# Sample attention: probabilities times values in plain float32, a small matmul per head in four bands of output rows

## Chip, cores and metric

The kernel runs on one core of a Trainium2 chip. Its time is that of one execution on the device, in microseconds (us), lower is better. Matmuls run on TensorE (PE in the profile), elementwise work on VectorE (DVE), ScalarE (ACT) and GpSimd (POOL); SyncE (SP) issues most DMAs.

## What is computed

One layer of a decoder step in float32, for a prompt of 512 tokens and for 64 sample tokens (8 sequences of 8 tokens, each with a past of 2048 keys in 16 pages of 128). An input projection feeds a pooling mixer and an attention over the keys that an indexer picks; then come an output projection and a gated feed-forward. The change is in the attention of the sample tokens:

```python
def attend(q, kg, vg, valid):
    s = jnp.einsum('bqhd,bqkhd->bqhk', q, kg, preferred_element_type=jnp.float32) * (HEAD_DIM ** -0.5)
    s = jnp.where(valid[:, :, None, :], s, NEG)
    p = jax.nn.softmax(s, axis=-1).astype(vg.dtype)
    return jnp.einsum('bqhk,bqkhd->bqhd', p, vg)
...
    kg = jnp.where(in_past, cache_k[layer, phys, off], k[bi, nidx])
    vg = jnp.where(in_past, cache_v[layer, phys, off], v[bi, nidx])
    return attend(q, kg, vg, valid).reshape(B, T, ATTN_WIDTH)
```

There are 8 heads of 128, so 64 rows (head, token) for each sequence. `cache_k` and `cache_v` hold pages of 128 keys x 8 heads x 128, 0.52 MB each.

## The kernel before

Float32 products are made from two float32r numbers, a high half (the rounded value, made by ScalarE) and a low half (the rest, made by VectorE or GpSimd). A product is high x high + high x low + low x high. The kernel is written engine by engine, with semaphores; each engine runs its own instructions in the order of the code.

The sample attention reads all 2048 keys of a sequence and hides those that were not picked by a large negative mask. `sequence(b, keys, values, ahead)` exists on TensorE, ScalarE and VectorE. One call scores the keys of sequence b and multiplies the values of sequence b-1 by their probabilities. It is called for b = 0 with keys alone, for b = 1 to 7 with both, and for b = 8 with values alone. Inside, c runs over 8 chunks of two pages:

- `k_turn(b, n)` on TensorE transposes the 8 heads of key page n (L1084), ScalarE makes the high half `kth` from PSUM, VectorE the low half `ktl` (L2026).
- `k_score(b, c)` multiplies them by the queries `qhl` (L1110, L1113) and adds the mask (L1107). VectorE copies the scores into `prob` (L2042 to L2046, function `scores`).
- `exponent(b)` on ScalarE makes exp(score - maximum) in `prob` and its sum in `small[:, 130]`.
- `p_turn(b, g)` on TensorE turns `prob` page by page, in three groups of 6, 6 and 5 (L1120 the first of a group, L1121 the others). ScalarE and VectorE make halves in `pt` (128 keys x 16 pages x high 64, low 64) and `ptn`, that of the new keys.
- `value_high` on ScalarE (L1512) makes the high half of each value page from `vpage`, a ring of four pages; the low half is made by GpSimd for even pages (L779) and by VectorE for odd ones (L2032).
- `pv(b, n)` on TensorE multiplies page n: weights are the 128 columns `pt[:, n, :]` (both halves of the 64 rows), the moving data 512 columns of the value's high half (L1159); then 64 weight columns with the low half (L1161); twice, for four heads each. All 64 rows meet all 8 heads, and only the diagonal blocks are of use. Banks 6 and 7 hold the sums. Page 16 stands for the new keys (L1158, L1159 with `vnh`, `vnl`).
- ScalarE scales the lower 64 rows by the inverse sum (L1565), VectorE adds the upper ones (L2098) in `orow`, `o_turn(b)` turns them (L1120, L1121), and the diagonal blocks are copied out.

SyncE loads `kpage` (ring of 4) and `vpage` (ring of 4) in the order of `load_pages`; a value page waits for the low half made four pages before. In the last pass SyncE also loads the pooling weights, the pooled rows `dback` and the first output weights. The pool projection (L1227) follows, then the output projection (L819).

## Time and profile before

| | us |
|---|---|
| median of 3 runs | 3282.69 |
| lowest, highest | 3278.5, 3285.51 |
| profiled execution | 3278.27 |
| its span | 3276.6 |
| matmul busy | 3106.6 (95%) |
| VectorE, ScalarE, GpSimd busy | 2000.6, 1088.2, 520.8 |
| DMA moved | 421.37 MB, mean 129 GB/s |

The span runs from the first to the last instruction. A MATMUL record lasts from its start until its result is out, about 0.27 us for 128 moving columns, while the next can start much earlier: what a matmul costs in a dense row is the distance of starts, not the duration. A row of the timeline that merges several records gives the start of the first and the time until the end of the last. Idle time of an engine stands in brackets, with what ended it.

### The profile page before, as it was taken

The numbers are of one execution on the slowest core, as the hardware profiler recorded it, in microseconds if no ns is written. First come the engines' busy times: TensorE is split into PE (matmuls) and PEld (weight loads), VectorE is DVE, ScalarE is ACT, GpSimd is POOL, SyncE is SP. The second block draws the span as 40 slices with busy tenths as digits, with TensorE's granted clock in tenths as the row PEclk, the third lists the DMA queues.
The fourth block names the chain that finished last, engine by engine and source line by source line (L and its number), as shares of the span: only waits on it lengthen the run. The fifth ranks groups of instructions, "written<-read, shape, count | busy, mean of one in ns | idle before, by whom it ended". The sixth has DMA issues, their size and how long they took to land.

```text
span 3276.6 us, 56129 instructions
## 1 busy us (share of the span) xinstructions
PE 3106.6 (95%) x22085; PEld 2918.5 (89%) x22085; DVE 2000.6 (61%) x2441; ACT 1088.2 (33%) x1372; POOL 520.8 (16%) x215
## 2 busy tenths in 40 slices
PE   7999999999899999789969999999999989999998
PEld 6997399999677777579969999999999989999997
DVE  4655288796688787731377777777777753233234
ACT  4222222111455665532243333333333332122122
POOL 4323323333013232343300000000000000000000
PEclk8999999999999999889979999999999999999999
DMA  6222323332177787763213323323323343333322
GB/s 211 70 71 65 103 79 99 99 89 83 64 263 278 260 301 260 256 196 95 80 66 118 118 91 117 110 91 117 117 91 117 110 167 112 108 98 109 99 80 85
DMA packets 396132, 421.37 MB, mean 129 GB/s; under 512 B 11896, under 2 KB 347113, under 8 KB 393505
## 3 DMA queue, kind: packets, MB, share of 16 engines
q1 hardware_dynamic: 381669, 408.18, 39.1%
q10 hardware_dynamic: 12292, 7.33, 0.7%
q0 software_dynamic: 2048, 4.20, 0.5%
q8 instruction: 80, 1.31, 0.2%
q14 instruction: 43, 0.35, 0.0%
HBM read 384.83 MB, written 35.06 MB: 128 GB/s over the span
## 4 chain that ended last, share of the span: by engine, by line
PE 62%; issue 25%; POOL 7%; DVE 3%; DMA 2%; SPq 0%; ACT 0%; POOLq 0%; DVEq 0%; ACTq 0%
PE PS L1278 29%; PE PS L1306 17%; PE PS L819 13%; POOL vlow L779 4%; POOL wl L736 2%; PE PS L888 1%; POOL HL L743 1%; DMA raw<-in_w_in 0%; DVE MC L2274 0%; DMA vpage<-in_cache_v 0%; DMA hraw_b<-h_keep 0%; PE PS L961 0%; PE PS L948 0%; DVE X L2249 0%; PE PS L1227 0%
## 5 line engine op out<-in xcount | busy, mean ns | idle before, releaser
L1278 PE MATMUL PS<-MC,hl 128*128 128x288 f32 x7392 | 991.2, 297 | 23.1 <-DVE MC L2274 10.0
L1278 PEld LDWEIGHTS PS<-MC,hl 128*128 128x128 f32 x7392 | 989.6, 190 | 24.6 <-issue 14.6
L1306 PE MATMUL PS<-GHL,w2hl 128*128 128x288 f32 x4224 | 565.8, 297 | 13.7 <-DVE GHL L2346 13.7
L1306 PEld LDWEIGHTS PS<-GHL,w2hl 128*128 128x128 f32 x4224 | 565.2, 189 | 14.2 <-DVE GHL L2346 14.2
L819 PE MATMUL PS<-HH,wh 128*128 128x288 f32 (+1 forms) x2112 | 462.8, 301 | 14.5 <-DVE HL L1803 4.6
L819 PE MATMUL PS<-HH,wl 128*128 128x288 f32 (+1 forms) x2112 | 453.6, 297 | 0.0
L819 PE MATMUL PS<-HL,wh 128*128 128x288 f32 (+1 forms) x2112 | 453.6, 297 | 0.0
L1609 ACT ACTIVATE hl<-fraw 128x1024 fp32r<-128x1024 f32 x264 | 280.0, 1061 | 483.7 <-PE PS L1278 351.0
L2175 DVE TENSOR_TENSOR hl<-fraw,hl 128x1024 fp32r<-128x1024 f32 x264 | 330.5, 1252 | 125.0 <-ACT hl L1609 120.9
L736 POOL TENSOR_TENSOR wl<-raw,wh 128x2048 fp32r<-128x2048 f32 x66 | 303.9, 4605 | 603.1 <-ACT wh L1332 603.1
L819 PEld LDWEIGHTS PS<-HH,wh 128*128 128x128 f32 (+1 forms) x2112 | 339.2, 188 | 25.6 <-POOL wl L736 8.4
L819 PEld LDWEIGHTS PS<-HL,wh 128*128 128x128 f32 (+1 forms) x2112 | 338.9, 188 | 1.7
L819 PEld LDWEIGHTS PS<-HH,wl 128*128 128x128 f32 (+1 forms) x2112 | 338.9, 188 | 1.6
L1332 ACT ACTIVATE wh<-raw 128x2048 fp32r<-128x2048 f32 x67 | 128.4, 1917 | 572.1 <-PE PS L819 566.5
L2373 DVE TENSOR_TENSOR X<-X,PS 128x576 f32<-128x576 f32 x64 | 48.2, 753 | 331.8 <-PE PS L1306 331.8
L1705 ACT ACTIVATE w2hl<-w2raw 128x1408 fp32r<-128x1408 f32 x64 | 88.5, 1384 | 433.0 <-PE PS L1306 428.9
L779 POOL TENSOR_TENSOR vlow<-vpage,vhigh 128x1024 fp32r<-128x1024 f32 x64 | 153.7, 2401 | 444.0 <-ACT vhigh L1512 444.0
L2026 DVE TENSOR_TENSOR ktl<-PS,kth 128x1024 fp32r<-128x1024 f32 x128 | 150.7, 1212 | 38.5 <-ACT kth L1497 38.5
L1512 ACT ACTIVATE vhigh<-vpage 128x1024 fp32r<-128x1024 f32 x128 | 129.5, 1052 | 123.6 <-PE PS L1161 108.5
L2032 DVE TENSOR_TENSOR vlow<-vpage,vhigh 128x1024 fp32r<-128x1024 f32 x64 | 138.6, 2166 | 16.2 <-ACT vhigh L1512 15.8
L1084 PE MATMUL PS<-cst,kpage 128*128 128x128 f32 x1024 | 134.1, 284 | 10.3 <-DVE ktl L2026 8.2
L1084 PEld LDWEIGHTS PS<-cst,kpage 128*128 128x128 f32 x1024 | 119.3, 146 | 24.6 <-issue 12.5
(227 smaller groups left out, 3282.6 us busy)
## 6 DMA issues: line engine op xcount, KB each, us to landing
kpage<-in_cache_k SPq DMA_DIRECT2D x128, 512.0 KB, 5.2
vpage<-in_cache_v SPq DMA_DIRECT2D x128, 512.0 KB, 4.8
raw<-in_w_in SPq DMA_DIRECT2D x50, 1024.0 KB, 5.7
fraw<-in_w_gate SPq DMA_DIRECT2D x22, 2048.0 KB, 8.0
fraw<-in_w_up SPq DMA_DIRECT2D x22, 2048.0 KB, 8.1
w2raw<-in_w_down SPq DMA_DIRECT2D x64, 704.0 KB, 4.8
raw<-in_w_out SPq DMA_DIRECT2D x16, 1024.0 KB, 5.9
h_keep<-sg SPq DMA_DIRECT2D x22, 576.0 KB, 2.8
```

The lines of the kernel that those rows point to most:

```text
L736: nc.gpsimd.tensor_tensor(wl[:, parity, :], raw[:, parity, :], wh[:, parity, :].bitcast(F32), ALU.subtract).then_inc(low_ready, 1)
L779: nc.gpsimd.tensor_tensor(low, vpage[:, n % 4, :], high.bitcast(F32), ALU.subtract).then_inc(v_low[0], 1)
L819: last = nc.tensor.matmul(out[:, n, :], w[:, parity, a:b], h[:, k, n * HALF:(n + 1) * HALF], start=(k == 0 and w is wh and h is HH), stop= ...
L1084: last = nc.tensor.transpose(PS[:, 2 * j + h // 4, (h % 4) * P:(h % 4 + 1) * P], kpage[:, n % 4, h * HD:(h + 1) * HD], ident)
L1278: last = nc.tensor.matmul(out, weights[:, w, k * P:(k + 1) * P], MC[i][:, h, k, :], start=(i in (0, 1, 3, 4) and k == 0 and w + h == 0), s ...
L1306: last = nc.tensor.matmul(pair(t)[:, n, :], w2hl[t % 2][:, w, f * P:(f + 1) * P], GHL[q % 2][:, h, f, n * HALF:(n + 1) * HALF], start=(f = ...
L1332: nc.scalar.activation(wh[:, parity, :], raw[:, parity, :], ACT.Copy).then_inc(high_ready, 1)
L1512: nc.scalar.activation(value_halves(n, last)[0], vpage[:, n % 4, :], ACT.Copy).then_inc(v_high, 1)
L1609: nc.scalar.activation(blocked(buffer_of(pp, uu, i)[:, 0, :]), weight_of(j, i), ACT.Copy).then_inc(f_high, 1)
L2026: v.tensor_tensor(ktl[place], PS[:, 2 * (n % 2):2 * (n % 2) + 2, :].rearrange("p a (h k) -> p (a h) k", h=4), kth[place].bitcast(F32), ALU ...
L2032: v.tensor_tensor(low, vpage[:, n % 4, :], high.bitcast(F32), ALU.subtract).then_inc(v_low[1], 1)
L2175: v.tensor_tensor(blocked(b[:, 1, :]), weight_of(uu % 2, i), blocked(b[:, 0, :]).bitcast(F32), ALU.subtract).then_inc(f_low, 1)
```

## The change

The value halves `vhigh`, `vlow`, `vnh`, `vnl` and the work that makes them are gone from ScalarE, VectorE and GpSimd. `vpage` is a ring of eight pages and TensorE reads it directly, as plain float32; a page's buffer is free when its matmuls are done (`v_used`). `pt` holds the probabilities once, in float32, with the new keys as page 16. `p_turn` multiplies `prob` by `inv_diag`, a 64x64 diagonal of inverse sums that VectorE makes in `inverse(b)`, so that the turned probabilities are already divided. `pv` runs one matmul per head: 8 weight columns (the head's tokens), 128 moving columns (the head's values), the output in rows 0, 32, 64 or 96 onward of bank 6 (heads 0 to 3) or 7 (heads 4 to 7). ScalarE copies both banks into `orow`, and `o_turn` transposes two blocks. Not shown: semaphore names, and the waits of the last pass, where the pooling weights' high half waits for value page 9 and that of the output weights for page 11.

```diff
-        vpage = in_w("vpage", [P, 4, NH * HD])
-        vhigh = in_w("vhigh", [P, 2, NH * HD], F32R)
-        vlow = in_w("vlow", [P, 2, NH * HD], F32R)
-
-        in_a = Place(OFF_A + KT * NT * 4)
-        vhigh2 = in_a("vhigh2", [P, 2, NH * HD], F32R)
-        vlow2 = in_a("vlow2", [P, 2, NH * HD], F32R)
+        vpage = in_w("vpage", [P, VRING, NH * HD])
...
-        orow = in_m2("orow", [NS, NH * HD])
+        orow = in_m2("orow", [P, 2, HD])
...
-        vnh = in_m("vnh", [NS, NH * HD], F32R)
-        vnl = in_m("vnl", [NS, NH * HD], F32R)
-
-        pt = in_m("pt", [P, NPG, 2 * NS], F32R)
+        vraw = in_m("vraw", [NS, NH * HD])
+        pt = in_m("pt", [P, NPG + 1, NS])
...
-                if not (isinstance(b, int) and b == 1 and n < 4):
-
-                    sp.wait_ge(v_low[n % 2], b * (NPG // 2) + (n // 2 - 1 - NPG // 2))
-                page(b - 1, n, vpage, cache_v, v_in)
+                if not (isinstance(b, int) and b == 1 and n < VRING):
+
+                    sp.wait_ge(v_used, b * NPG + (n + 1 - VRING - NPG))
+                page(b - 1, n, vpage, VRING, cache_v, v_in)
...
                 for n in range(n0, n1):
                     w = PAGE if n < NPG else NS
-                    last = turn_rows(n == n0, PS[0:w, 5, (n - n0) * NS:(n - n0 + 1) * NS],
-                                     prob[:, n * PAGE:n * PAGE + w])
+                    last = nc.tensor.matmul(PS[0:w, 5, (n - n0) * NS:(n - n0 + 1) * NS],
+                                            prob[:, n * PAGE:n * PAGE + w], inv_diag[:, :], start=True, stop=True)
                 last.then_inc(pt_turned, 1)
 
             def pv(b, n):
 
                 for g in range(3):
                     if n == GROUPS[g][0]:
-                        pe.wait_ge(pt_low, b * 3 + (g - 2))
+                        pe.wait_ge(pt_copied, b * 3 + (g - 2))
                 if n == 0:
 
                     pe.wait_ge(out_read, b)
-                if n == GROUPS[2][0]:
-                    pe.wait_ge(ptn_low, b)
                 if n < NPG:
-                    pe.wait_ge(v_low[n % 2], b * (NPG // 2) + (n // 2 + 1 - NPG // 2))
-                    vh, vl = value_halves(n, is_number(b, DB))
-                    p = pt[:, n, :]
+                    if n == NPG - 1:
+                        pe.wait_ge(ptn_copied, b)
+                    pe.wait_ge(v_in[n % VRING], b * (2 * 16) + (16 * (n // VRING + 1) - 2 * 16))
+                    rows, values = P, vpage[:, n % VRING, :]
                 else:
-                    pe.wait_ge(vn_low, 1)
-                    p, vh, vl = ptn[:, :], vnh, vnl
-
+                    rows, values = NS, vraw
+
+                for h in range(NH):
+                    band = h % 4 * 32
+                    last = nc.tensor.matmul(PS[band:band + DT, 6 + h // 4, 0:HD], pt[0:rows, n, h * DT:(h + 1) * DT],
+                                            values[0:rows, h * HD:(h + 1) * HD], start=(n == 0), stop=(n == NPG))
+                last.then_inc(v_used if n < NPG else s_out, 1)
+
+            def o_turn(b):
+
+                pe.wait_ge(ptn_copied, b)
+                pe.wait_ge(o_ready, b)
                 for a in range(2):
-                    cols = slice(a * 512, (a + 1) * 512)
-                    if n == NPG:
-                        nc.tensor.matmul(PS[0:NS, 6 + a, :], p[:, 0:NS], vl[:, cols], start=False, stop=False)
-                    last = nc.tensor.matmul(PS[:, 6 + a, :], p, vh[:, cols], start=(n == 0), stop=(n == NPG))
-                    if n < NPG:
-                        last = nc.tensor.matmul(PS[0:NS, 6 + a, :], p[:, 0:NS], vl[:, cols], start=False, stop=False)
-                last.then_inc(v_used if n < NPG else s_out, 1)
-
-            def o_turn(b):
-
-                pe.wait_ge(pt_low, b * 3)
-                pe.wait_ge(ptn_low, b)
-                pe.wait_ge(o_ready, b)
-                for h in range(NH):
-                    last = turn_rows(h == 0, PS[:, 5, h * NS:(h + 1) * NS], orow[:, h * HD:(h + 1) * HD])
+                    last = nc.tensor.transpose(PS[:, 5, a * P:(a + 1) * P], orow[:, a, :], ident)
                 last.then_inc(o_turned, 1)
...
-            def value_high(b, n):
-                act.wait_ge(v_in[n % 4], b * (4 * NPG) + (16 * (n // 4 + 1) - 4 * NPG))
...
-                nc.scalar.activation(value_halves(n, last)[0], vpage[:, n % 4, :], ACT.Copy).then_inc(v_high, 1)
...
-            def prob_high(b, g):
+            def prob_copy(b, g):
                 act.wait_ge(pt_turned, b * 3 + (g - 2))
                 if g == 0:
 
                     act.wait_ge(out_read, b)
                 n0, n1 = GROUPS[g][0], min(GROUPS[g][1], NPG)
-                nc.scalar.activation(pt[:, n0:n1, 0:NS],
+                nc.scalar.activation(pt[:, n0:n1, :],
                                      PS[:, 5, 0:(n1 - n0) * NS].rearrange("p (n r) -> p n r", r=NS), ACT.Copy
-                                     ).then_inc(pt_high, 1)
+                                     ).then_inc(pt_copied, 1)
                 if g == 2:
-                    nc.scalar.activation(ptn[:, 0:NS], PS[0:NS, 5, (n1 - n0) * NS:(n1 - n0 + 1) * NS], ACT.Copy
-                                         ).then_inc(ptn_high, 1)
+                    nc.scalar.activation(pt[0:NS, NPG, :], PS[0:NS, 5, (n1 - n0) * NS:(n1 - n0 + 1) * NS], ACT.Copy
+                                         ).then_inc(ptn_copied, 1)
...
-                    act.wait_ge(s_inv, 2 * b)
                     act.wait_ge(s_out, b)
-                    nc.scalar.activation(orow[:, :], PS[NS:2 * NS, 6:8, :].rearrange("p a n -> p (a n)"), ACT.Copy,
-                                         scale=small[NS:2 * NS, 131:132]).then_inc(low_out, 1)
+                    nc.scalar.activation(orow[:, :, :], PS[:, 6:8, 0:HD], ACT.Copy).then_inc(o_ready, 1)
...
-            def value_low(b, n):
-                dve.wait_ge(v_high, b * NPG + (n + 1 - NPG))
-                high, low = value_halves(n, is_number(b, DB))
-                v.tensor_tensor(low, vpage[:, n % 4, :], high.bitcast(F32), ALU.subtract).then_inc(v_low[1], 1)
...
+            def inverse(b):
+                dve.wait_ge(s_exp, b)
+                v.reciprocal(small[0:NS, 131:132], small[0:NS, 130:131]).then_inc(s_inv, 1)
+                dve.wait_ge(s_inv, b)
+                v.tensor_scalar(inv_diag[:, :], ident[0:NS, 0:NS], small[0:NS, 131:132], None, ALU.mult
+                                ).then_inc(inv_spread, 1)
...
-                    v.reciprocal(small[NS:2 * NS, 131:132], small[0:NS, 130:131]).then_inc(s_inv, 1)
-                    v.reciprocal(small[0:NS, 131:132], small[0:NS, 130:131]).then_inc(s_inv, 1)
-                    dve.wait_ge(s_inv, 2 * b)
-                    dve.wait_ge(low_out, b)
-                    v.scalar_tensor_tensor(out=orow[:, :], in0=PS[0:NS, 6:8, :].rearrange("p a n -> p (a n)"),
-                                           scalar=small[0:NS, 131:132], in1=orow[:, :], op0=ALU.mult, op1=ALU.add
-                                           ).then_inc(o_ready, 1)
                 if ahead:
```

The engines' queues change in these places (names as in the lists above; row numbers count within a kernel). TensorE, the pass that stands in the loop, the end of a score block and the value block of pages 0 and 1, before:

```order
1531 L1108 MATMUL PS<-ktl,qhl 64x256
1532 L1110 MATMUL PS<-kth,qhl 128x256
1533 L1148 ISA
1534 L1159 MATMUL PS<-vhigh,pt 128x512
1535 L1161 MATMUL PS<-vlow,pt 64x512
1536 L1159 MATMUL PS<-vhigh,pt 128x512
1537 L1161 MATMUL PS<-vlow,pt 64x512
1538 L1159 MATMUL PS<-vhigh,pt 128x512
1539 L1161 MATMUL PS<-vlow,pt 64x512
1540 L1159 MATMUL PS<-vhigh,pt 128x512
1541 L1161 MATMUL PS<-vlow,pt 64x512
1542 L1082 REGISTER_ALU
```

and in the changed kernel:

```order
1530 L1084 MATMUL PS<-kth,qhl 128x256
1531 L1117 ISA
1532 L1124 MATMUL PS<-vpage,pt 8x128 x16
1533 L1056 REGISTER_ALU
1534 L1058 MATMUL PS<-cst,kpage 128x128 x8
```

Eight matmuls of 512 moving columns for two pages have become sixteen of 128, at the same place of the queue. TensorE, the first two groups of turned probabilities, before:

```order
1505 L1120 MATMUL PS<-cst,prob 128x64
1506 L1121 MATMUL PS<-cst,prob 128x64 x5
1507 L1079 REGISTER_ALU
1508 L1082 REGISTER_ALU
1509 L1084 MATMUL PS<-cst,kpage 128x128 x8
1510 L1082 REGISTER_ALU
1511 L1084 MATMUL PS<-cst,kpage 128x128 x8
1512 L1129 ISA
1513 L1120 MATMUL PS<-cst,prob 128x64
1514 L1121 MATMUL PS<-cst,prob 128x64 x5
```

and in the changed kernel:

```order
1505 L1102 MATMUL PS<-inv_diag,prob 128x64 x6
1506 L1053 REGISTER_ALU
1507 L1056 REGISTER_ALU
1508 L1058 MATMUL PS<-cst,kpage 128x128 x8
1509 L1056 REGISTER_ALU
1510 L1058 MATMUL PS<-cst,kpage 128x128 x8
1511 L1098 ISA
1512 L1102 MATMUL PS<-inv_diag,prob 128x64 x6
```

Their place is the same; L1121 was a transpose, and L1102 is a product by a diagonal. VectorE, chunk 2, before (`ktl` low halves of keys, `pt` low halves of probabilities, `prob` scores, `vlow` a low half of values):

```order
703 L2026 TENSOR_TENSOR ktl<-PS,kth 128x8x128
704 L2024 REGISTER_ALU
705 L2026 TENSOR_TENSOR ktl<-PS,kth 128x8x128
706 L2056 REGISTER_ALU
707 L2060 TENSOR_TENSOR pt<-PS,pt 128x6x64
708 L2036 REGISTER_ALU
709 L2042 COPY prob<-PS 64x256
710 L2044 TENSOR_TENSOR prob<-PS,prob 64x256
711 L2046 TENSOR_REDUCE small<-prob 64x1
712 L2030 REGISTER_ALU
713 L2032 TENSOR_TENSOR vlow<-vpage,vhigh 128x1024
```

and in the changed kernel:

```order
701 L1967 TENSOR_TENSOR ktl<-PS,kth 128x8x128
702 L1965 REGISTER_ALU
703 L1967 TENSOR_TENSOR ktl<-PS,kth 128x8x128
704 L1972 REGISTER_ALU
705 L1978 COPY prob<-PS 64x256
706 L1980 TENSOR_TENSOR prob<-PS,prob 64x256
707 L1982 TENSOR_REDUCE small<-prob 64x1
```

Between two score copies only the two key halves are left.

## Rows read from the trace of the kernel before

**Rows 1.** Windows: stretch, length, busy us of each engine, clock, DMA share, GB/s.

```profile
1003.00:1063.00 60.00, 55.56 (x388) 44.52 (x389) 50.35 (x64) 35.84 (x41) 19.04 (x8) 1.00 0.80 281
1063.00:1126.00 63.00, 58.80 (x379) 47.07 (x378) 50.47 (x67) 35.89 (x41) 19.03 (x8) 0.92 0.76 275
...
944.20:1366.20 422.00, 391.37 (x2623) 315.29 (x2622) 348.02 (x440) 248.70 (x284) 133.22 (x56) 0.97 0.79 276
1366.20:1420.40 54.20, 31.89 (x106) 18.84 (x106) 29.16 (x29) 29.38 (x34) 26.13 (x10) 0.66 0.56 197
```

**Rows 2.** Timeline of TensorE, one chunk: start, us, line, out<-in, shape, count.

```profile
1016.91 1.91 PE L1084 MATMUL PS<-cst,kpage 128*128 128x128 f32 x16
1018.57 0.36 PE L1110 MATMUL PS<-kth,qhl 128*128 128x256 f32 x1
...
1020.93 0.39 PE L1159 MATMUL PS<-vhigh,pt 128*128 128x512 f32 x1
1021.16 0.39 PE L1161 MATMUL PS<-vlow,pt 128*64 128x512 f32 x1
...
1022.85 0.43 PE L1120 MATMUL PS<-cst,prob 64*128 64x64 f32 x2
```

**Rows 3.** Timeline of TensorE, end of a pass.

```profile
1052.52 1.04 PE L1084 MATMUL PS<-cst,kpage 128*128 128x128 f32 x8
1055.20 0.50 PE L1159 MATMUL PS<-vhigh,pt 128*128 128x512 f32 x1 [1.65 <-POOL vlow L779]
...
1057.14 0.50 PE L1159 MATMUL PS<-vhigh,pt 128*128 128x512 f32 x1 [0.75 <-DVE vlow L2032]
```

**Rows 4.** Waits of TensorE from 944 to 1366: us, times, longest.

```profile
PE PS L1159 <- POOL vlow L779: 13.3, 7, 2.7
PE PS L1110 <- DVE prob L2044: 5.4, 7, 1.3
```

**Rows 5.** DMA queue from 1015 to 1050: packets, MB, share of 16 engines.

```profile
q1 hardware_dynamic: 3159, 11.54, 93.1%
```

**Rows 6.** Timeline of TensorE, plain float32 matmuls of the prompt's attention.

```profile
863.30 1.16 PE L1069 MATMUL PS<-pxt,vprompt 128*128 128x128 f32 x8
```

**Rows 7.** Timeline of TensorE, a score block with three weight shapes.

```profile
1014.21 0.28 PE L1110 MATMUL PS<-kth,qhl 128*128 128x256 f32 x1
1014.32 0.28 PE L1113 MATMUL PS<-ktl,qhl 128*64 128x256 f32 x1
1014.53 0.33 PE L1107 MATMUL PS<-maskS,pick 64*64 64x256 f32 x1
```

**Rows 8.** Timeline of TensorE, turned probabilities of groups 0 and 1.

```profile
1008.53 0.43 PE L1120 MATMUL PS<-cst,prob 64*128 64x64 f32 x2
1008.80 0.47 PE L1121 MATMUL PS<-cst,prob 64*128 64x64 f32 x5
1009.87 2.22 PE L1084 MATMUL PS<-cst,kpage 128*128 128x128 f32 x16 [0.59 <-DVE ktl L2026]
1012.02 0.43 PE L1120 MATMUL PS<-cst,prob 64*128 64x64 f32 x2
...
1012.70 0.38 PE L1110 MATMUL PS<-kth,qhl 128*128 128x256 f32 x1
```

**Rows 9.** The page's groups, low halves on GpSimd: busy us, mean ns, idle.

```profile
L779 POOL TENSOR_TENSOR vlow<-vpage,vhigh 128x1024 fp32r<-128x1024 f32 x64 | 153.7, 2401 | 444.0 <-ACT vhigh L1512 444.0
```

**Rows 10.** Timeline of TensorE, weights with 16 columns.

```profile
67.86 0.43 PE L819 MATMUL PS<-HH,wl 128*16 128x288 f32 x2
```

**Rows 11.** Timeline of TensorE, end of the last pass.

```profile
1414.59 0.39 PE L1159 MATMUL PS<-vnh,ptn 64*128 64x512 f32 x1
1419.11 0.65 PE L1120 MATMUL PS<-cst,orow 64*128 64x64 f32 x2 [4.12 <-DVE orow L2098]
...
1420.44 0.85 PE L1227 MATMUL PS<-DH,wh 128*128 128x288 f32 x2
```

**Rows 12.** Timeline, first keys of the stage.

```profile
906.24 3.65 PE L1084 MATMUL PS<-cst,kpage 128*128 128x128 f32 x16 [4.83 <-DVE ktl L2026]
```

110 lines of the change are left out of this document (30 added, 80 removed).

## The prediction

> **What bounds the kernel now.** I read the windows by stage first, then the timeline of TensorE through one pass of the batch loop, then the waits of TensorE, then the DMA queue of the same stretch. The stage that the change touches runs from 899 to 1420 us. It has one pass that only turns and scores keys (batch 0), seven passes that score the keys of batch b and multiply the values of batch b-1, and one last pass with values alone. The seven take 422.0 us, 60.3 each, and TensorE is busy for 391.4 of them [rows 1]. A chunk in the middle of a pass is four blocks end to end: sixteen key transposes from 1016.91, a score block from 1018.57, two value pages from 1020.93 to the next start at 1022.85 [rows 2]. That is 1.66 + 2.36 + 1.92 us, with no idle time that a wait causes. So in the middle of a pass TensorE's own instructions are the bound, and whatever VectorE, ScalarE and GpSimd do is cover. The value pages cost 0.23 us per 512-column matmul, four per page, 0.92 us a page.
>
> TensorE does wait at the end of a pass. There page 14 starts 2.68 us after the start of the eight transposes ahead of it, which need 0.9, and page 15 starts 1.94 us after page 14 where 0.92 is usual: both wait for the low halves of the values [rows 3]. Over the seven passes the waits for low halves on GpSimd are 13.3 us and those for DVE's copies of scores 5.4 [rows 4]. Two kinds of pass follow: one of about 59.2 us at clock 1.00, and one of 63 at 0.92 [rows 1]: in the second the clock fell to 1.2 GHz after TensorE had stood idle at that end of pass. The DMA queue is the next limit: in the middle of a pass 11.54 MB move in 35 us with the 16 engines 93.1% taken [rows 5], so about 354 GB/s is all there is. A pass moves 32 pages of 0.524 MB, 16.8 MB, so no pass can be shorter than 47 us.
>
> **The change part by part.** All sums are against the profiled execution, 3278.3 us, with a span of 3276.6. The median of the three runs is 4.4 us above it, and I add that at the end.
>
> 1. **Value matmuls.** A page had four matmuls with 512 moving columns; now it has eight in plain float32, with 8 weight columns and 128 moving columns, each head's output in the next of four 32-row bands. Plain float32 of 128 moving columns is in the trace: eight records of such products take 1.16 us, of which the last record is 0.28, so starts are 0.126 apart on average with the pauses between two units in it, and each matmul is two records [rows 6]. I take 0.112 for a record in a dense row, which is what a float32r matmul of 256 columns keeps [rows 7], and twice 128 columns is what a record streams. One after another, a page is 8 x 0.224 = 1.79 us. If matmuls in different bands ran wholly beside each other four at a time, it would be 0.45. Between these stands this: the two records of one head use the same band and have to follow each other, records start in order, but the first record of the next head goes to another band and can start beside the second of this one. Then a head costs one record, 0.112, and a page 0.90. Nothing in this trace uses a second band, so all three are open. I take 0.90, since in-order starts forbid 0.45, and the change goes to consecutive heads in consecutive bands, so 1.79 needs the array to serve one band at a time. In its own sentences: the Trainium skill, "TensorE: Matmul & The Clock Gate", Part 3, states that matmuls in different column groups run concurrently, and that three of them measured 2.38 times as fast; by that factor a page would be an estimated 0.75 us. No run here shows it yet.
>    A change of array shape can cost. From 128x64 to 64x64 weights the next start is 0.21 us away instead of 0.11; between 128x128 and 128x64 it is 0.11 either way [rows 7]. Our matmuls change the number of columns, not of rows, so the nearest row says nothing is lost. I take 0.05 per change, sixteen changes a pass: 0.8. The Trainium skill, "TensorEngine Tiling (Array Packing)", Key Properties, says that changing the tiling mode drains TensorE; these rows show no drain where columns alone change, and one of about 0.1 us where rows do. By the rule sixteen changes would cost 1.6 us instead of 0.8, an estimate.
>    Sum for a pass: 17 pages (the last is that of the new keys) x (0.90 - 0.92) + 0.8 = +0.5 us. Bounds: 17 x (0.45 - 0.92) = -8.0 and 17 x (1.79 - 0.92) + 1.6 = +16.4.
> 2. **Turning the probabilities.** They are multiplied by a diagonal of inverse sums instead of transposed, so each of the 17 is two records. The one non-transposed turn of each group now takes 0.27 us to the next start (8.53 to 8.80); a group of six takes 0.68 (12.02 to 12.70) [rows 8]. Six plain ones are 1.62. Group 1 pays 0.94 and group 2 0.74. Group 0 is followed by key transposes that start at 1009.87 because they wait for VectorE; it began at 1008.53 [rows 8], so 1.34 of its 1.62 us are covered: +0.1 with the pause behind it. Sum +1.8, between 1.2 (two records at 0.11 throughout) and 2.6 (no cover).
>    VectorE gets a reciprocal and a 64x64 product before the first key of chunk 1. It has to wait for the exponential there, but ScalarE makes that key's high half behind the same exponential and takes 1 us for it, which covers the 0.4 us.
> 3. **Output rows.** The two big products on ScalarE and VectorE become one copy, and nine turning records become two transposes: -0.5.
> 4. **Value halves gone.** GpSimd's 2.4 us for every even page vanish [rows 9], and VectorE's for every odd one. In the middle they were cover. At the end of a pass they were the wait: 2.68 - 0.9 and 1.94 - 0.92 give -2.8. The DVE score copies stand in VectorE's queue behind a low half: -0.7 of the 0.8 per pass. Without this idle time the clock has no cause to fall: the mean pass is 60.3 and the undisturbed 59.2, -1.0. What is late next is the DMA, at 47 us, or the exponential at the start of a pass; neither ends last.
>    Narrow weights might themselves let the clock fall. The last two of the matmuls with 16 weight columns take 0.43 us together [rows 10], 0.30 of it one matmul's duration, so they are 0.13 apart, the full rate for 288 columns after many more of their kind; that speaks against it.
>    Per pass: +0.5 + 1.8 - 0.5 - 2.8 - 0.7 - 1.0 = -2.7, or 57.6 us. Seven passes: -19.
> 5. **Last pass.** From 1366 to 1420 TensorE is busy for 31.9 us of 54.2 at clock 0.66; the DMA share is 0.56 [rows 1]. Every page went DMA, ScalarE, GpSimd or VectorE, then TensorE, and the halves limited how many could be on their way. With eight buffers pages 0 to 7 are there when the first probability is. Pages 8 to 15 and 1.05 MB of output weights, 5.2 MB, follow from about 1377: 15 us at 354 GB/s, landing until about 1396. Two pages, the copy and the turns end it at 1399. Before, the last value matmul began at 1414.59, the turns waited 4.12 us for VectorE's sum of rows and began at 1419.11, and the pool projection began at 1420.44 [rows 11]. Its low half needs 1.9 + 4.5 us after page 9 and is ready by then. -21, between -10 and -25.
> 6. **Start of the stage.** The first key halves waited for the halves of the new values, and TensorE for them, 4.83 us in all [rows 12]. VectorE saves 1.2 us and ScalarE's queue is free: -2.
>
> Sum: -19 - 21 - 2 = -42, so 3236 for the profiled execution, and with the 4.4 us to the median about **3240**.
>
> **The rivals.** *A: one band at a time (slower).* Page 1.79 us. A pass gets 17 x 0.89 = 15.1 more than forecast, 72.7 us; seven are +87. The last pass is bound by TensorE: 1376 + 17 x 1.79 + turns gives 1410, -10. With -2 that is +75: 3358. It decides from 0.15 us a head: 119 pages in seven passes, with 12 us lost in the last, use up the 42 at 0.32 us more per page, 1.22 instead of 0.90. For it speaks that every plain float32 product of the trace is served one at a time, and that each occupies two records; against it that the bands share no output rows and no weights. *B: bands wholly independent (faster still).* A page 0.45, the pass 50 by TensorE, but so near the 47 us of DMA that I take 51: -65, last pass -22, start -2: 3194. The Trainium skill's page "TensorE: Matmul & The Clock Gate" would come nearer to this: with the estimated 0.75 us a page the time would be an estimated 3222. Against it stands the order of starts. *C: the clock falls under 8-column weights.* Half rate in the value blocks doubles 0.90 and costs as much as A, more with the keys: 3370 or above; the 16-column rows speak against it. *D: the trade is even.* Pages near 1.2 us, from pauses between a head's records: within the measurement.
>
> **How the numbers follow.** Forecast 0.50, on its own 3218 to 3262 (page 0.80 to 1.05, last pass -10 to -25). A 0.33, 3335 to 3375. B 0.10. C 0.04, D 0.03. About 0.2% is what a measurement of this kernel can tell from no change. Faster: 0.48 of the forecast's 0.50, and B, 0.58. Within 0.2%: 0.05. Slower: 0.37. The range has to take in A; I leave out B, C and the far end of A: 3205 to 3368.
>
> **What would show it.** Starts of the value matmuls' records: 0.11 per head is the forecast, 0.22 is A, 0.06 is B. Chunk of 5.9 us and pass of 58 against 7.6 and 73. No wait of TensorE longer than 1 us at the end of a pass, and clock near 1.00 through the seven. Probability turns of 1.6 us per group of six. Pool projection starting near 20 us earlier relative to the last pass's start. The forecast is wrong first of all if two bands cannot work at once, and next if the DMA queue, already 93% taken, lets TensorE wait for pages.

## The result and the profile after

The changed kernel takes 3179.9 us (median of 4 runs, 3178.8 to 3180.7), the kernel before 3280.6 (4 runs, 3276.4 to 3285.5). The ratio is 0.970, 95% interval 0.968 to 0.972: 3.0% faster. The profiled execution has a span of 3177.9 us against 3276.6, 98.7 less.

Windows of the changed kernel: start of the stage, the seven passes, the last pass, and 35 us in the middle of a pass.

```profile
899.40:941.70 42.30, 37.81 (x298) 34.51 (x298) 33.62 (x49) 18.48 (x21) 0.00 (x0) 0.96 0.68 228
941.70:1289.20 347.50, 339.69 (x4107) 292.88 (x4106) 213.62 (x348) 137.90 (x172) 0.00 (x0) 1.00 0.91 336
1289.20:1322.60 33.40, 23.47 (x312) 16.31 (x312) 6.84 (x16) 12.51 (x18) 5.13 (x2) 0.58 0.96 342
1000.00:1035.00 35.00, 34.65 (x416) 29.93 (x414) 22.33 (x32) 12.29 (x15) 0.00 (x0) 1.00 0.97 366
```

The seven passes went from 422.0 us [rows 1] to 347.5, 49.6 each. A pass in the middle takes 50.0 us; the last of the seven, which turns no keys ahead, is shorter. Most of the gain is there: start of the stage -3 (44.7 to 41.7 us, counted from its first key transposes, at 899.45 before and 900.02 after), seven passes -74.5, last pass -20.8 (54.2 to 33.4), all the rest -0.3. The clock is 1.00 through the passes where it was 0.97, TensorE is busy for 97.8% of them, and the DMA share has risen from 0.79 to 0.91.

Timeline of TensorE in the changed kernel, one chunk, as in [rows 2]: start, us, line, shape, count.

```profile
1066.04 1.06 PE L1124 MATMUL PS<-vpage,pt 128*8 128x128 f32 x32
1067.03 1.97 PE L1058 MATMUL PS<-cst,kpage 128*128 128x128 f32 x16
1068.75 0.36 PE L1084 MATMUL PS<-kth,qhl 128*128 128x256 f32 x1
...
1071.20 1.06 PE L1124 MATMUL PS<-vpage,pt 128*8 128x128 f32 x32
```

The two value pages take 0.99 us to the next start, where they took 1.83 to 1.92. The first and the last of the 32 records start 1.06 - 0.28 = 0.78 us apart (one record is 0.273 us long, which the records of these groups average), so a group of four takes 0.11 us; within a group the trace has the four starts 6 to 7 ns apart. A page, four such groups, takes 0.44 us. The chunk is 5.16 us long instead of 5.94. The other thing to see is small: keys take 1.72 us where they took 1.66, scores 2.45 where they took 2.36 and the value block 0.99 where 8 x 0.11 is 0.88. I put that down to the changes of array shape; runs 5 and 11 vary their number.

End of a pass, the same timeline, as in [rows 3]:

```profile
1086.41 1.09 PE L1058 MATMUL PS<-cst,kpage 128*128 128x128 f32 x8
1087.44 1.06 PE L1124 MATMUL PS<-vpage,pt 128*8 128x128 f32 x32
1088.43 0.62 PE L1124 MATMUL PS<-vraw,pt 64*8 64x128 f32 x16
1088.98 1.09 PE L1058 MATMUL PS<-cst,kpage 128*128 128x128 f32 x8
```

What took 2.68 and then 4.15 us takes 1.03 and 1.54. All that TensorE waits for in the seven passes, as in [rows 4]: us, times, longest.

```profile
PE PS L1084 <- DVE qhl L1955: 5.1, 7, 0.9
PE PS L1084 <- DVE prob L1980: 2.5, 7, 0.4
PE PS L1058 <- DVE ktl L1967: 0.2, 1, 0.2
```

The DMA queue from 1000 to 1035 us, as in [rows 5], and the turned probabilities, as in [rows 8]:

```profile
q1 hardware_dynamic: 3513, 12.79, 96.9%
```

```profile
1046.96 1.55 PE L1102 MATMUL PS<-inv_diag,prob 64*128 64x64 f32 x12
1048.44 2.09 PE L1058 MATMUL PS<-cst,kpage 128*128 128x128 f32 x16
1050.46 1.55 PE L1102 MATMUL PS<-inv_diag,prob 64*128 64x64 f32 x12
1051.94 0.39 PE L1084 MATMUL PS<-kth,qhl 128*128 128x256 f32 x1
```

A group of six costs 1.48 us to the next start, where group 0 cost 1.34 and group 1 0.68. Last, the end of the last pass, as in [rows 11]:

```profile
1319.72 1.04 PE L1124 MATMUL PS<-vpage,pt 128*8 128x128 f32 x16 [0.39 <-DMA vpage<-in_cache_v]
1320.69 1.04 PE L1124 MATMUL PS<-vraw,pt 64*8 64x128 f32 x16
1322.32 0.66 PE L1133 MATMUL PS<-cst,orow 128*128 128x128 f32 x2 [0.60 <-ACT orow L1512]
1322.63 0.59 PE L1191 MATMUL PS<-DH,wh 128*128 128x288 f32 x1
```

The last pass is bound by the DMA queue (share 0.96): its pages take 0.97 us at half clock and TensorE still waits for data.

Where a pass went: TensorE's time by kind of work, each start counted to the next, mean of six passes (1002.93 to 1366.18 before, 991.44 to 1289.18 after). A wait counts to the work ahead of it, so most of the -1.87 of the key transposes is the old wait for page 14's low half.

```
                      before   after
values                 18.83    8.88   -9.95
key transposes         16.74   14.87   -1.87
scores                 21.54   21.31   -0.23
turned probabilities    2.46    4.28   +1.82
output rows             0.97    0.27   -0.70
pass, us               60.5    49.6   -10.9
```

### The profile page after: what moved, and what is told of

It reads as the page before. It is cut to its first block, busy times and chain, and to the rows that moved or that the text cites. A ratio compares the mean times of both kernels' runs of the same rounds, so it can differ in the third digit from the quotient of the medians.

```text
span 3177.9 us, 58915 instructions
## 1 busy us (share of the span) xinstructions
PE 3046.1 (96%) x23773; PEld 2892.7 (91%) x23773; DVE 1843.1 (58%) x2336; ACT 959.6 (30%) x1243; POOL 367.2 (12%) x151
## 4 chain that ended last, share of the span: by engine, by line
PE 80%; DVE 4%; issue 1%; DMA 1%; ACT 1%; SPq 0%; DVEq 0%; ACTq 0%
PE PS L1242 30%; PE PS L793 19%; PE PS L1270 18%; PE PS L1058 3%; PE PS L1084 2%; PE PS L1124 2%; PE PS L1087 1%; PE PS L1102 1%; PE PS L1043 1%; DVE ktl L1967 1%; ACT kth L1461 1%; PE PS L1022 0%; DVE MC L2189 0%; PE PS L1082 0%; PE PS L1081 0%
## 5 line engine op out<-in xcount | busy, mean ns | idle before, releaser
L1461 ACT ACTIVATE kth<-PS 128x1024 fp32r<-128x1024 f32 x128 | 125.0, 1022 | 174.5 <-PE PS L1058 174.4
L1084 PE MATMUL PS<-kth,qhl 128*128 128x256 f32 x512 | 132.1, 291 | 8.9 <-DVE qhl L1955 5.1
L2266 DVE TENSOR_TENSOR w2hl<-w2raw,w2hl 128x1408 fp32r<-128x1408 f32 x64 | 104.1, 1626 | 45.5 <-ACT w2hl L1646 45.5
L1058 PEld LDWEIGHTS PS<-cst,kpage 128*128 128x128 f32 x1024 | 111.8, 142 | 15.2 <-issue 12.3
```

What stands on the lines that cost most here:

```text
L1058: last = nc.tensor.transpose(PS[:, 2 * j + h // 4, (h % 4) * P:(h % 4 + 1) * P], kpage[:, n % 4, h * HD:(h + 1) * HD], ident)
L1084: last = nc.tensor.matmul(PS[:, 4, 0:w], qhl[:, h * P:(h + 1) * P], kh[:, h, :], start=(h == 0), stop=(h == NH - 1))
L1461: nc.scalar.activation(kth[:, c % 2, :, (n % 2) * PAGE:(n % 2 + 1) * PAGE], PS[:, 2 * (n % 2):2 * (n % 2) + 2, :].rearrange("p a (h k) -> ...
L2266: v.tensor_tensor(w2hl[t % 2][:, 1, :], w2raw[:, t % 2, :], w2hl[t % 2][:, 0, :].bitcast(F32), ALU.subtract).then_inc(f_low, 1)
```

## The experiments

My theory after the result: the forecast's sum is right except for the price of a page, because bands work side by side for both records of a head, and each record waits only for its own band. Rivals: the price hangs on the order in which the bands are served; or the page was not the cause, and the ring of eight buffers was.

**1. One band.** All heads write rows 0 to 7, so that the sums of different heads are mixed.

```
-                    band = h % 4 * 32
-   ... matmul(PS[band:band + DT, 6 + h // 4, 0:HD], ..., start=(n == 0), stop=(n == NPG))
+   ... matmul(PS[0:DT, 6 + h // 4, 0:HD], ..., start=(n == 0 and h % 4 == 0), stop=(n == NPG and h % 4 == 3))
```

> The changed kernel with all eight heads of a page in one band: every output goes to rows 0 to 7, heads 0 to 3 summed into bank 6 and 4 to 7 into bank 7, so the sample attention's sums are mixed; count, shapes and order of the matmuls are unchanged. Theory 'a band is a queue of its own' (a record starts as soon as its band is free): all records share a band, a page costs 16 x 0.11 = 1.79 us, a middle chunk 1.72 + 2.45 + 3.6 = 7.8 us, a pass 50.0 + 17 x 1.35 = 73 us less a little DMA wait, the kernel about 3180 + 7 x 22 + 10 = 3345 us. Rival 'the two records of a head run beside each other even in one band': a page costs 0.9 us, a pass 57.6, the kernel about 3235. Rival 'the small size alone made it cheap, bands do nothing': a page stays at 0.44 us and the kernel at 3180.

Measured 3339.9 us (ratio 1.019, 1.015 to 1.023). Timeline of TensorE:

```profile
1023.24 3.66 PE L1123 MATMUL PS<-vpage,pt 128*8 128x128 f32 x32
```

(3.66 - 0.28) / 31 = 0.109 us from start to start: a page is 1.75 us and a pass 71.6. This is rival A of the prediction, and by its working: page 1.79, pass 72.7. Count, shapes and order of the matmuls are those of the changed kernel, so the bands alone make the difference between a gain of 3% and a loss of 2%.

**2. Two bands.** Heads alternate between two bands, and two heads are mixed in each sum.

```
+   band = h % 2 * 32     (start and stop go by h % 4 < 2 and h % 4 >= 2)
```

> The changed kernel with the heads of a page alternating between two bands, rows 0 and 32 (sums of different heads are mixed there). Band as a queue: half the records per band, a page costs 8 x 0.11 = 0.89 us, which is the price that the prediction took; a pass 50.0 + 17 x 0.45 = 57.7 us, the kernel 3180 + 7 x 7.7 + 1 = about 3235 us. Rival 'two records of a head run together': 0.44 us, no change from 3180. Rival 'bands do nothing': 3180 too, so this run and the one with one band together tell them apart.

Measured 3226.3 us (0.983, 0.979 to 0.988).

```profile
1008.63 1.92 PE L1124 MATMUL PS<-vpage,pt 128*8 128x128 f32 x32
```

32 records start in 16 pairs, 15 steps of (1.92 - 0.28) / 15 = 0.109 us: 0.88 us a page, and a pass of 56.8. With this price the prediction's sum gives 57.6 a pass. So my 0.90 was the price of two bands, and four cost half of it.

**3. Another order.** Heads in pairs: 0, 0, 32, 32, 64, 64, 96, 96.

```
+   band = h // 2 * 32     (and the output in bank 6 + h % 2)
```

> The changed kernel with two consecutive heads in the same band (0, 0, 32, 32, 64, 64, 96, 96) instead of 0, 32, 64, 96, 0, 32, 64, 96; heads come out in another order, the rest is unchanged. Theory 'each band has its own queue and records wait only for their band': a page stays near 0.44 us, at most 0.55, the kernel between 3178 and 3195. Rival 'records start in program order, and only neighbours in different bands run beside each other': four records of one band stand in a row, of which only the last runs beside the first of the next band, so a page costs about 13 x 0.11 = 1.4 us, a pass 66 us, and the kernel about 3295 us.

Measured 3181.2 us (0.970, 0.967 to 0.974).

```profile
1009.43 1.08 PE L1124 MATMUL PS<-vpage,pt 128*8 128x128 f32 x32
```

1.08 against 1.06 us: four records in a row of the same band do not hold up the next band by more than that. The trace does not name the band of a record, but the first four of this block start within 0.04 us and the next four 0.11 us later. Since one band starts a record only every 0.109 us (run 1), those four belong to four bands, and the first record for rows 96 starts ahead of the second for rows 0, which the program has earlier. So a record waits for its own band and not for the record ahead of it. These two orders cost the same; the number of bands sets the price.

**4. A ring of four value buffers** instead of eight.

```
-VRING = 8
+VRING = 4
+        in_w("unused", [P, 4, NH * HD])     (the other four pages stay empty)
```

> The changed kernel with four value pages in the ring instead of eight, all else the same. Theory 'the ring matters in the last pass alone, as DMA lead': the middle passes stay at 50 us, since a page is asked for one chunk later but still 5 us before use; the last pass gets up to 5 us longer, the kernel 3180 to 3187. Rival 'at 91% of the DMA engines the middle passes live on the deeper ring': TensorE waits for pages by 1 to 3 us a pass, the kernel 3190 to 3205.

Measured 3266.4 us (0.996, 0.994 to 0.998). That is a miss: the ring is worth 86 us of the gain of 101. Neither the eight buffers without the four bands (run 1) nor the four bands with four buffers and this order of loads bring the gain. The kernel before with a ring of eight was not run. TensorE's waits from 942 to 1340, and below them SyncE's in one pass (1004 to 1064):

```profile
PE PS L1059 <- DMA kpage<-in_cache_k: 30.5, 21, 3.4
PE PS L1125 <- DMA vpage<-in_cache_v: 10.1, 12, 2.3
```

```profile
SPq L577 <- PE PS L1125: 18.3, 6, 9.6
```

TensorE waits for keys three times as long as for values, and the keys' ring was not touched. SyncE issues both from one queue, in order. It stands for 18.3 us of a pass at a full ring of values, up to 9.6 at once, and the key loads stand behind that wait. In a pass of the changed kernel (1041 to 1092) it waits 10.5 us for buffers of the keys and never for one of the values. Over the middle of a pass the clock falls too, and the DMA share with it:

```profile
1000.00:1035.00 35.00, 32.95 (x313) 28.87 (x305) 17.15 (x30) 13.25 (x18) 0.00 (x0) 0.84 0.67 228
```

**8. Ring of four, values issued later.** To tell the depth of the ring from the queue in front of it, SyncE issues values 2c-2 and 2c-1 beside keys 2c+2 and 2c+3, one chunk later.

```
-                    for n in (2 * c, 2 * c + 1):
+                    for n in (2 * c - 2, 2 * c - 1):
                         if values and n >= 0:
                             v_page(b, n)
+                if values:
+                    v_page(b, NPG - 2)
+                    v_page(b, NPG - 1)
```

> Four value buffers as in the ring-of-four run, but SyncE issues the loads of the values one chunk later (pages 2c-2 and 2c-1 beside keys 2c+2 and 2c+3), so that it never stands at a full ring with key loads behind it. Theory 1 (the ring of four was slow because the wait for a buffer also held back the key loads in SyncE's queue): waits for kpage fall from 30 us to under 5, the seven passes come back to within 2 us each of those with eight buffers, and what is left is the last pass: 3190 to 3205. Theory 2 (four pages on the way are too few to cover the latency of a load and the bursts): waits for vpage take the place of those for kpage, 3250 or more.

Measured 3203.3 us (0.975, 0.973 to 0.978): 63 of the 86 us are back, with the same four buffers. The first row is TensorE's longest wait from 942 to 1300, the second SyncE's in one pass.

```profile
PE PS L1128 <- DMA vpage<-in_cache_v: 8.5, 7, 2.2
```

```profile
SPq L577 <- PE PS L1128: 10.9, 6, 3.1
```

Waits for keys are gone from the answer altogether. A pass is 51.1 us (50.0 with eight buffers). Half of the 23 us that are left is the last pass, 44.8 us instead of 33.1 from output turn to output turn: there only values are loaded, and there depth itself counts.

**5 and 11. Longer and shorter blocks of values.** In run 5 the values come in blocks of four pages, four blocks fewer per pass; in run 11 they are split so that a pass has five blocks more.

```
 run 5
-                    if values and c >= 2:
-                        pv(b, 2 * c - 4)
-                        pv(b, 2 * c - 3)
+                    if values and c in (3, 5, 7):
+                        for n in range(2 * c - 6, 2 * c - 2):
+                            pv(b, n)
 ...
 run 11
+                    if values and c >= 3:
+                        pv(b, 2 * c - 4)
                     if c and keys:
                         k_score(b, c - 1)
```

> The values are multiplied in blocks of four pages (at chunks 3, 5 and 7) and one of five at the end of the pass, instead of two pages in every chunk. The instructions are the same; a pass has about eight changes of shape fewer between 128-column and 32-column weights. Theory 1 (a change of shape costs about 0.12 us, as the pauses around the blocks read): -1.0 us per pass, 48.6 instead of 49.6, 7 us in all, about 3173. Theory 2 (the pauses are the same as those between any two units): no change, 3180. Theory 3 (the DMA queue is so near its limit that holding value buffers for two chunks longer lets TensorE wait for pages): slower, 3185 to 3200.

> The price of a change of array shape, from the other side: the two pages of a chunk are no longer one block; in chunks 3 to 7 the first stands between the key transposes and the scores, the second behind the scores: five blocks more per pass, the same instructions. If a block costs 0.27 us in pauses (0.12 before its first start, 0.09 and 0.06 around it, as the starts of four-page blocks and two-page blocks read): +1.35 us per pass, 51.3, and 3189. If what the four-page blocks gained came from other waits: no change, 3180.

Measured 3169.3 us (0.966, 0.964 to 0.968) and 3188.8 (0.972, 0.970 to 0.973). The pass goes from 50.0 to 48.5, and to 51.2. A block of four in run 5, and a cut block in run 11:

```profile
1004.56 1.93 PE L1124 MATMUL PS<-vpage,pt 128*8 128x128 f32 x64
```

```profile
1016.86 0.62 PE L1124 MATMUL PS<-vpage,pt 128*8 128x128 f32 x16
1017.41 1.97 PE L1058 MATMUL PS<-cst,kpage 128*128 128x128 f32 x16
1019.30 0.62 PE L1124 MATMUL PS<-vpage,pt 128*8 128x128 f32 x16
```

One page alone takes 0.55 us to the next start, two 0.99, four 1.86: 0.11 per block and 0.44 per page. Around a block the keys lose 0.06 to 0.18 and the scores 0.02 to 0.09. Run 5 has 4 x 0.27 = 1.1 us less of this and is also rid of a wait for VectorE's score copies (2.5 / 7 = 0.36 us per pass, gone from its waits). Run 11 has 5 x 0.31 = 1.55 us more and is rid of the same wait: +1.2. Both meet the measured pass. The price hangs on the number of blocks; that it is the emptying of the array at a change of shape is not shown. The expectation for run 5 was of the right sign and too small, as it counted neither the whole price nor the wait.

**6 and 9. Transposes instead of products with the diagonal.** In run 6 the probabilities are scaled in place, the first six pages by VectorE and the rest by GpSimd; in run 9 only GpSimd scales, groups 1 and 2.

```
 GpSimd, once per pass
+                pool.wait_ge(s_inv, b)
+                for part in (prob[:, 6 * PAGE:12 * PAGE], prob[:, 12 * PAGE:]):
+                    nc.gpsimd.tensor_tensor(part, part, small[0:NS, 131:132].broadcast_to([NS, part.shape[1]]), ALU.mult)
 TensorE, behind the first turn of the group
+                        last = nc.tensor.transpose(out, rows, ident[0:NS, 0:NS])
```

> The probabilities are multiplied by the inverse sums in place before they are turned (the first six pages by VectorE, the others by GpSimd), and turned by transposes again instead of by two-record plain float32 products with the diagonal. The output is the same in exact arithmetic. The step of my prediction was +1.8 us per pass for the products. If that step holds, and TensorE is the bound of the pass: -2 us per pass, 14 in all, and 3166. If the DMA queue is the bound (the pass of 49.6 is already at it): no change, 3178 to 3181, and TensorE waits for pages. If GpSimd's product is late (64 x 768 at about 2 us each after the exponential): TensorE waits at group 1, no gain.

> As the kernel with scaled probabilities, but only groups 1 and 2 are scaled in place, by GpSimd, and turned by transposes; group 0 keeps the plain float32 products with the diagonal, so that nothing waits for a product of VectorE behind the exponential. Theory 1 (the scaled kernel lost its gain in the wait ahead of group 0 and in the clock that fell after it; the two-record products really cost about 0.6 us per group of six): the waits at the turns vanish, the pass is 50.0 - 1.2 = 48.8 us, clock back to 1.00, 3172. Theory 2 (the products' price is covered anyway by VectorE's and the DMA queue's pace): the pass stays at 50.0, 3180.

Measured 3187.1 us (0.971, 0.969 to 0.973) and 3188.3 (0.972, 0.970 to 0.973): both slower than the changed kernel by 7 and 8 us, against an expected gain of 8 to 14. The turned groups did become short (in run 9, to the next start, 0.93 us with the clock down, and 0.60). In both TensorE waits ahead of group 0: the score block there takes 3.83 us to the next start in run 6 and 3.46 in run 9, instead of 2.46 (second pass of the loop). The timelines of VectorE, GpSimd and TensorE in run 9 show why:

```profile
995.21 0.15 DVE L2005 RECIPROCAL small<-small 64x1 f32<-64x1 f32 x1 [1.81 <-ACT prob L1479]
995.40 1.55 DVE L2007 TENSOR_SCALAR inv_diag<-cst,small 64x64 f32<-64x64 f32 x1
```

```profile
995.45 2.56 POOL L763 TENSOR_TENSOR prob<-prob,small 64x768 f32<-64x768 f32 x2 [48.45 <-DVE small L2005]
```

```profile
997.06 1.52 PE L1111 MATMUL PS<-inv_diag,prob 64*128 64x64 f32 x12 [0.94 <-issue]
998.51 3.33 PE L1064 MATMUL PS<-cst,kpage 128*128 128x128 f32 x16
```

The 64x64 product for the diagonal takes 1.55 us; it takes 0.25 in the changed kernel. It ends at 996.95, 0.22 us after the first of GpSimd's two products (1.28 us each, from 995.45) is over, which is about its own length. TensorE starts the turns 0.11 us later. The profile calls this wait "issue" and names no engine for it. After it the clock falls: sixteen key transposes take 3.25 us to the next start, 1.2 more than the 2.02 in the changed kernel, and from 942 to 1276 us the clock is 0.96 where it is 1.00 in the changed kernel's passes.

**13. ScalarE scales groups 1 and 2.** As run 9, with GpSimd idle.

```
 ScalarE, behind the two high halves that follow the exponential (group 2 behind the next copy)
+                nc.scalar.activation(part, part, ACT.Copy, scale=small[0:NS, 131:132])
```

> The probabilities of groups 1 and 2 are scaled in place by ScalarE, behind the two high halves that follow the exponential, and turned by transposes; GpSimd does nothing. Group 0 keeps its products with the diagonal. Theory 1 (in the kernel in which GpSimd scaled them, VectorE's 64x64 product for the diagonal took 1.55 us instead of 0.25 because it could not run beside GpSimd's product, and TensorE stood 1.2 us longer ahead of group 0, and the clock fell after it): the 1.55 are 0.25 again, the group-0 wait is gone, turns of 0.67 and 0.61 us instead of 1.48 and 1.29, pass 48.5, 3169. Theory 2 (the wait ahead of group 0 came from TensorE's own changed sequence, as the profile names no releaser): 3188 again, whichever engine scales.

Measured 3167.7 us (0.966, 0.963 to 0.969), a pass of 48.5, with no wait ahead of group 0 and a clock of 1.00. Run 9 and run 13 differ only in the engine that scales, and by 20.6 us. So TensorE's changed sequence was not the cause. A usual pass differs by 2.5 us (51.0 and 48.5): 1.0 is the wait, the rest the slower work behind it while the clock is down.

**15. GpSimd again, started behind the diagonal,** with values in blocks of four.

```
-                pool.wait_ge(s_inv, b)
+                pool.wait_ge(inv_spread, b)
```

> GpSimd scales as before, in the kernel with four-page blocks, but starts only when VectorE has made the diagonal. Theory 1 (the two collide): the diagonal takes 0.25 us, the wait of 1.2 us ahead of group 0 goes; GpSimd's 2.56 us now meet VectorE's subtractions of the key halves. If those read one input from PSUM and are not held up: pass 46.7, 3159. If they are held up too, the first pass its wait on to the scores of chunk 1: 47.9, 3167 as before. Theory 2 (no collision): the pass stays at 47.9.

Measured 3158.7 us (0.963, 0.960 to 0.966), 21 us below the changed kernel, with passes of 47.0. Its pair is run 10 (below), which differs from it in this one wait: 3167.1 us and passes of 47.9. There the score block ahead of group 0 takes 3.42 us to the next start, here 2.46. In run 10 the clock holds (0.99 from 942 to 1276 us), so the wait costs no more than its own length. VectorE and GpSimd:

```profile
994.24 0.25 DVE L2006 TENSOR_SCALAR inv_diag<-cst,small 64x64 f32<-64x64 f32 x1
994.95 2.36 DVE L1978 TENSOR_TENSOR ktl<-PS,kth 128x1024 fp32r<-128x1024 f32 x2 [0.47 <-ACT kth L1472]
```

```profile
994.56 2.56 POOL L763 TENSOR_TENSOR prob<-prob,small 64x768 f32<-64x768 f32 x2 [44.86 <-DVE inv_diag L2006]
```

The diagonal is back at 0.25 us. VectorE's subtractions of the keys lie beside GpSimd's products for 2.2 of their 2.36 us and keep their 1.18 each, as in the changed kernel (2.35 for two); they read one input from PSUM. The Trainium skill, "SBUF — State Buffer", section "SBUF: two separate sides", says that VectorE and GpSimd have one pair of ports in common, which some of VectorE's operations use: whichever of the two starts first holds it for its whole instruction, while the other stands. The rows agree: 1.55 us beside GpSimd, 0.25 without, and no loss for the subtraction. Which of the two started first in run 9 they don't tell, as the starts are 0.05 us apart.

**7, 10 and 14. Both edits together** (scaling as in runs 6, 9 and 13, values in blocks of four pages).

> Both of the two edits before: probabilities scaled in place and turned by transposes, values in blocks of four pages. Nothing but the two prices added: -3 us per pass, 21 in all, 3159, the fastest kernel of the study. By the queue: a pass moves 16.8 MB, 46 to 47 us at 360 GB/s, so most of the gain is given back as waits for pages: 3170.

> The same with values in blocks of four pages. If the two prices add: pass 48.5 - 1.2 = 47.3 us and 3161. If the DMA queue, 97% taken at a pass of 50.0, is the bound from about 48: waits for pages take up the gain, 3167 to 3170.

> The same with values in blocks of four pages. If all adds: pass 48.5 - 1.5 = 47.0 us, 3159. The pass without half of the value products stopped at 47.1 with TensorE waiting for scores in VectorE's queue and the DMA queue at 98%, so this is near the floor; if the queue cuts in earlier, 3163 to 3167.

Measured 3179.0 us (0.967, 0.964 to 0.970), 3167.1 (0.965, 0.964 to 0.967) and 3160.2 (0.963, 0.960 to 0.966), passes of 48.1 to 51.1, 47.9 and 47.0 us. Run 7 is inconclusive on its own: two prices and the collision are in it. Run 14 is clean: from run 5 to run 14 only the turning of groups 1 and 2 differs, and a pass loses 1.5 us (48.5 to 47.0). That is the price of the eleven products. The DMA queue held: TensorE has no wait for pages in runs 10 and 14. Run 10's 3167.1 us is what I had written down for a bound by that queue, but the 0.9 us a pass that it has over run 15 are the wait ahead of group 0. Window of run 14:

```profile
1000.00:1035.00 35.00, 35.00 (x493) 31.04 (x492) 22.07 (x33) 12.28 (x15) 0.00 (x0) 1.00 0.98 375
```

**12. Half of the value products.**

```
+                for h in range(NH) if n in (0, NPG) else range(NH // 2):
```

> The value products of heads 4 to 7 are left out in pages 1 to 15, so a page needs half of TensorE's time and the same bytes (their part of the sums is not computed). If the DMA queue is the next bound: the pass falls from 50.0 only to 46 or 47 (16.8 MB at the 366 GB/s that 35 us of the changed kernel moved), TensorE waits for pages, 3160. If TensorE's time alone sets it: 15 x 0.22 = 3.3 us less, 46.7, without waits for pages, 3155. A pass above 48 would say that the two share something else.

Measured 3159.0 us (0.963, 0.961 to 0.964), a pass of 47.1, no wait for pages. TensorE's longest wait in sum from 942 to 1276:

```profile
PE PS L1084 <- DVE prob L1980: 5.5, 7, 0.8
```

Of the 3.3 us taken away 2.9 are gained. The rest is a longer wait (5.5 instead of 2.5 us over the seven passes) for VectorE's score copies. At 47.1 us TensorE's own time is still the bound of a pass, with VectorE next; the DMA queue, 98% taken from 1000 to 1035 us, makes nothing wait yet. No run has a middle pass below 47.0 us, so where the queue would stop it stays open.

## Why the prediction was right or wrong

The sign was right; the size was not: 3240 forecast, 3179.9 measured, outside the range of 3205 to 3368. By its own steps:

1. **Value matmuls: the step that failed.** "In-order starts forbid 0.45" led to 0.90 us a page; it is 0.44. I had each record wait until the one ahead of it had started, and let a band's second record hold up the next head. Runs 1 to 3 show the rule: 0.109 us per record of one band, and nothing between bands, so that 4, 2 and 1 bands give 0.44, 0.88 and 1.75 us. The rival with independent bands had 0.45 us, a pass of 50 by TensorE and 3194 in all, and I gave it 0.10. It was the case that came true, with passes of 49.6; it is 14 us too high, 10 of them by the 51 us that it took for a pass and 4.4 by what it added for the median, which here is that of the profiled execution. In the forecast's own sum the term is 17 x (0.44 - 0.90) = -7.8 us per pass: -2.7 - 7.8 = -10.5, against a measured -10.6. That the two meet is in part luck, as points 2 and 5 say. The Trainium skill, "TensorE: Matmul & The Clock Gate", Part 3, tells of matmuls in different column groups at work at once, three of them 2.38 times as fast; here four groups are 4.0 times as fast as one. Its rule pointed the right way, against my reading.
2. **Changes of shape: too small.** I took 0.05 each, sixteen a pass, 0.8 us. By runs 5 and 11 a block of values costs 0.27 to 0.31 in changes, eight blocks 2.2 to 2.5 us. The rows of before had no change to 8 columns, and the nearest one (columns alone, no loss) misled. The Trainium skill, "TensorEngine Tiling (Array Packing)", Key Properties, says that changing the mode drains TensorE; the traces agree in that a change costs something, 0.14 to 0.16 us, and the estimate of 1.6 us by that rule was the nearer one.
3. **Turned probabilities: +1.8 forecast, +1.82 measured.** The sum is exact by luck: groups 1 and 2 are 1.48 and 1.29 us instead of the 1.62 and 1.35 that I took, so they pay 0.80 and 0.69 and not 0.94 and 0.74, while group 0 pays 0.33 and not 0.1. Runs 5 and 14 put the price of eleven of the seventeen at 1.5 us per pass by taking it away.
4. **Output rows: -0.5 forecast, -0.70 measured.**
5. **Halves gone: -2.8 for the end of the pass, -0.7 for score copies, -1.0 for the clock.** The waits for low halves are gone and the clock is 1.00. The score copies still cost 2.5 / 7 = 0.36 us instead of 0.77, so that part gave -0.4. All waits of TensorE in the view of [rows 4] add up to 30.2 us before and 7.8 after, 3.2 less per pass where I had 3.5; the wait for the new queries grew, from 1.7 to 5.1 us in all. The clock may have been worth more than 1.0: 0.97 instead of 1.00 in the window of the seven passes is 0.03 x 60.3, an estimate of up to 1.8 us a pass. With these, the terms as measured are -8.2 + 2.2 to 2.5 + 1.8 - 0.7 - 3.2 - 1.8, or -9.9 to -9.6: about 1 us of the measured -10.6 has no cause that a run shows.
6. **Last pass: -21 forecast, -20.8 measured,** and bound by the DMA queue as worked out. **Start of the stage: -2 forecast, -3 measured.**
7. **What I said is late next.** I wrote "so about 354 GB/s is all there is", and no pass below 47 us. The 11.54 MB in 35 us are 330 GB/s, the pace at which pages were asked for, and 354 is that divided by the share of 93.1%. In the changed kernel 35 us move at 366 GB/s, in run 14 at 375, so the division gave no limit. No middle pass of a run was shorter than 47.0 us, but no page was waited for there either. The floor did not matter to the result; it made rival B look worse, as if the queue stood right behind it. And "neither ends last" was true only because of the eight buffers. I gave the ring a place in the last pass alone; runs 4 and 8 show that with four in the same order of loads six of the passes would have taken 60 us more (357.9 instead of 297.7 from the first output turn to the seventh).

The other rivals: A's price of a page, 1.79, is what one band costs (1.75, run 1), and its total of 3358 compares with 3339.9. C is out: the clock did not fall under 8-column weights (1.00). The range failed since it ended at 3205, above the rival that came true: I spent the two tenths that may be left out on the side where my own argument, a single untested sentence on in-order starts, was weakest.

## What to carry to other kernels

When a change brings matmuls with few weight columns, spread them over all four 32-row bands: the price of a row of them is that of the fullest band, in both orders that were run, plus 0.3 us for each block of them between full-width work, so make the blocks long. Give the loads behind one in-order queue enough buffers, or issue them later: a wait at a full ring is paid by whatever is queued behind it, here the keys. And when a bound rests on an argument and no row shows it, keep the case it forbids inside the range.

## What the runs showed of the hardware that I had not expected

- Four plain float32 matmuls with 8 weight columns and 128 moving columns are two records each. In four bands four records start within 0.02 us and the next four 0.109 us later; in one band each starts 0.109 us after the last. Both records of a product go by this rule.
- A block of such matmuls between full-width ones costs 0.27 to 0.31 us beyond its own starts.
- VectorE's 64x64 product by a per-row scalar took 1.55 us instead of 0.25 while GpSimd multiplied 64x768 elements in another tile of SBUF. VectorE's subtraction with one input in PSUM was not held up at all beside the same product (1.18 us each).
- The wait that this made showed as "issue" and not as a wait for VectorE. With the fall of the clock behind it, 1.0 us of wait cost 2.5 us per pass in run 9 against run 13; without such a fall it cost 0.9 in run 10 against run 15.
- One core's queue moved 375 GB/s over 35 us with 98% of the engines' time taken; in the kernel before it moved 330 with a share of 93%, and dividing the one by the other (354) gave no limit.
